# The HGRN2 scan's 64-token chunks joined two by two, and attention probabilities turned by transposes instead of diagonal products

### What does this kernel compute?

```python
def mixer_a(cols, cos, sin):                  # per group: banded softmax attention
    ...
    probs = jnp.exp(scores - lse[..., None])
    out = jnp.einsum('brhnqk,brhnkd->brhnqd', probs, vb)
    ...
def hgrn2_scan(q, z, v, lb):                  # CHUNK = 64
    f = lb + (1.0 - lb) * jax.nn.sigmoid(z)
    logf = jnp.log(f)
    k = (1.0 - lb) * jax.nn.sigmoid(-z)
    ...
    cum = jnp.cumsum(logf, axis=3)            # within a chunk
    total = cum[:, :, :, -1:, :]
    mid = cum[:, :, :, CHUNK // 2 - 1:CHUNK // 2, :]
    att = jnp.einsum('nbhtc,nbhsc->nbhts', q * jnp.exp(cum - mid), k * jnp.exp(mid - cum))
    att = jnp.where(tril, att, 0.0)
    o_intra = jnp.einsum('nbhts,nbhsv->nbhtv', att, v)
    q_dec = q * jnp.exp(cum)
    k_dec = k * jnp.exp(total - cum)
    chunk_decay = jnp.exp(total[:, :, :, 0, :])
    def step(state, inp):
        q_c, k_c, v_c, d_c = inp
        o_c = jnp.einsum('bhtc,bhcv->bhtv', q_c, state)
        state = d_c[..., None] * state + jnp.einsum('bhsc,bhsv->bhcv', k_c, v_c)
        return state, o_c
    ...
def reference(...):
    for i in range(2):
        proj = rms_norm(x, g_mix_pre[i]) @ w_in[i]
        # branches A (attention), B (HGRN2), C (short convolution), gated, merged, @ w_out, residual
        # then a dense SwiGLU (layer 0) or 8 experts (layer 1), then the per-layer embedding
```

### What does the change do?

The mask and the cumulative sum now run over 128 tokens, so that a block of 128 takes the place of a chunk. The scores of a block's first and second half against themselves are made as before; those of the second half against the first come from an extra 64x64 product of `h2` with itself, whose two halves hold the keys and the queries decayed to the border between them. One state per direction is left: the early block's keys and values give it, and the late block's queries read it. The state updates on VectorE and the copy of chunk decays go away, and half of the key transposes. The first score step stands after unit 14 (28) instead of 13 (27). In attention, VectorE multiplies the probabilities by the reciprocal sums in place, and TensorE turns them with transposes against the identity.

```diff
@@ -123,7 +123,7 @@
         A = {f"a{x}{g}": area(3 * g + j) for g in range(NG) for j, x in enumerate("qkv")}
         B = {"zf": area(9), "zb": area(10), "q": area(11), "inp": area(12), "gate": area(13)}
         hL, hC, h1, h2 = area(14), area(15), area(16), area(17)
-        kdT = area(18)
+        kdT = area(18, 512)
         attT = area(19)
...
-        HD_D, HD_L = 29, 73
-        HA_D, HA_L = 8, 19
-        HP_D, HP_L = 6, 14
+        HD_D, HD_L = 26, 67
+        HA_D, HA_L = 12, 27
+        HP_D, HP_L = 4, 10
...
+        def early(ap, d):
+
+            b = 0 if d == 0 else 1
+            return ap.rearrange("p (h b t) -> p h b t", h=NH, b=NT)[:, :, b, :]
+
+        def late(ap, d):
+
+            return early(ap, 1 - d)
+
+        def first_half(ap, d, blocks=NH * NT):
+
+            c = 0 if d == 0 else 1
+            return ap.rearrange("p (j c t) -> p j c t", j=blocks, c=2)[:, :, c, :]
+
+        def second_half(ap, d, blocks=NH * NT):
+
+            return first_half(ap, 1 - d, blocks)
 
...
                 if step == 2:
-                    act.wait_ge(h_dve, hdve(i, d, 8))
+                    act.wait_ge(h_dve, hdve(i, d, 9))
                     act.activation(h1, hL, ACT.Exp).then_inc(h_act, 1)
                     act.wait_ge(h_act, hact(i, d, 4))
                     act.activation(hL, hL, ACT.Exp, scale=-1.0).then_inc(h_act, 1)
                 if step == 3:
                     act.activation(h2, h2, ACT.Exp).then_inc(h_act, 1)
-                    act.activation(hC, hC, ACT.Exp).then_inc(h_act, 1)
+                    act.activation(late(hC, d), late(hC, d), ACT.Exp).then_inc(h_act, 1)
+                    for h in range(NH):
+                        act.activation(early(hC, d)[:, h, :], early(hC, d)[:, h, :], ACT.Exp, scale=-1.0,
+                                       bias=small[:, 32 + h:33 + h]).then_inc(h_act, 1)
                 if step == 4:
 
                     act.wait_ge(h_pe, hpe(i, d, 2))
-                    act.activation(kdT, ps[:, 2048:3072], ACT.Copy).then_inc(h_act, 1)
+                    act.activation(kdT, bank(4), ACT.Copy).then_inc(h_act, 1)
...
                 end, mid = (CH - 1, CH // 2 - 1) if d == 0 else (0, CH // 2)
+                total = P - 1 if d == 0 else 0
...
                     dve.tensor_tensor(chunked(hL), cv, cv[:, :, mid:mid + 1].to_broadcast([P, 16, CH]),
                                       ALU.subtract).then_inc(h_dve, 1)
-                    dve.tensor_tensor(chunked(h2), cv[:, :, end:end + 1].to_broadcast([P, 16, CH]), cv,
-                                      ALU.subtract).then_inc(h_dve, 1)
+                    edge = first_half(hC, d)[:, :, end:end + 1].to_broadcast([P, 8, CH])
+                    dve.tensor_tensor(first_half(h2, d), edge, first_half(hC, d), ALU.subtract).then_inc(h_dve, 1)
+                    dve.tensor_copy(small[:, 32:36].rearrange("p (h a) -> p h a", a=1),
+                                    early(hC, d)[:, :, total:total + 1])
+                    dve.tensor_tensor(second_half(h2, d), second_half(hC, d), edge, ALU.subtract).then_inc(h_dve, 1)
...
                 if step == 3:
-                    dve.wait_ge(h_act, hact(i, d, 7))
-                    dve.tensor_copy(small[:, 32:48].rearrange("p (c a) -> p c a", a=1),
-                                    chunked(hC)[:, :, end:end + 1]).then_inc(h_dve, 1)
+
+                    dve.wait_ge(h_act, hact(i, d, 6))
                     for h in range(NH):
-                        a = h2[:, S * h:S * h + S]
-                        dve.scalar_tensor_tensor(out=a, in0=z[:, S * h:S * h + S], scalar=oms[h], in1=a,
+                        a = first_half(h2[:, S * h:S * h + S], d, NT)
+                        dve.scalar_tensor_tensor(out=a, in0=first_half(z[:, S * h:S * h + S], d, NT), scalar=oms[h],
+                                                 in1=a, op0=ALU.mult, op1=ALU.mult).then_inc(h_dve, 1)
+                    dve.tensor_tensor(second_half(h2, d), second_half(h2, d), second_half(B["q"], d), ALU.mult)\
+                       .then_inc(h_dve, 1)
+                    dve.wait_ge(h_act, hact(i, d, 11))
+                    for h in range(NH):
+                        a = early(hC, d)[:, h, :]
+                        dve.scalar_tensor_tensor(out=a, in0=early(z, d)[:, h, :], scalar=oms[h], in1=a,
                                                  op0=ALU.mult, op1=ALU.mult).then_inc(h_dve, 1)
+                    dve.tensor_tensor(late(hC, d), late(hC, d), late(B["q"], d), ALU.mult).then_inc(h_dve, 1)
                 if step == 4:
-                    dve.wait_ge(h_dve, hdve(i, d, 14))
-                    dve.tensor_tensor(hC, hC, B["q"], ALU.mult).then_inc(h_dve, 1)
-                if step == 5:
                     dve.wait_ge(z_att, 2 * i + d + 1)
 
                     dve.wait_ge(h_pe, hpe(i, d, 1))
                     if d:
-                        dve.wait_ge(h_dve, hdve(i, 1, 19))
+                        dve.wait_ge(h_dve, hdve(i, 1, 24))
                     dve.copy_predicated(attT.rearrange("p (c t) -> p c t", t=P),
                                         causal[d].rearrange("p (a t) -> p a t", a=1).to_broadcast([P, 8, P]),
                                         ps[:, 2048:3072].rearrange("p (c t) -> p c t", t=P)).then_inc(h_dve, 1)
-                if step == 6:
+                if step == 5:
                     dve.wait_ge(h_pe, hpe(i, d, 3))
-                    dve.tensor_copy(hS, bank(4)).then_inc(h_dve, 1)
-                if step in (7, 8):
-
-                    c = step - 6
-                    if d:
-                        c = NCH - 1 - c
-                    dve.wait_ge(h_pe, hpe(i, d, step - 3))
-                    dve.wait_ge(h_dve, hdve(i, d, 21 + 4 * (step - 7)))
-                    for h in range(NH):
-                        a = hS[:, HD * h:HD * h + HD]
-                        dve.scalar_tensor_tensor(out=a, in0=a, scalar=small[:, 32 + NCH * h + c:33 + NCH * h + c],
-                                                 in1=ps[:, 2048 + HD * h:2048 + HD * h + HD],
-                                                 op0=ALU.mult, op1=ALU.add).then_inc(h_dve, 1)
+                    dve.tensor_copy(hS, bank(5)).then_inc(h_dve, 1)
...
-                    if nh:
-                        dve.wait_ge(at_t, 2 * nh)
                     for q in range(2):
-                        dve.tensor_scalar(adiag[:, P * q:P * q + P], ident, small[:, 22 + q:23 + q], None, ALU.mult)\
-                           .then_inc(at_dve, 1)
+                        a = aP[:, 512 * q:512 * q + 512]
+                        dve.tensor_scalar(a, a, small[:, 22 + q:23 + q], None, ALU.mult).then_inc(at_dve, 1)
...
             def h_step(i, d, step):
-                chunks = range(NCH) if d == 0 else range(NCH - 1, -1, -1)
                 v = B["inp"]
-
-                def inter(c):
-
-                    for h in range(NH):
-                        ins = pe.matmul(ps[:, 3072 + S * h + CH * c:3072 + S * h + CH * c + CH],
-                                        hS[:, HD * h:HD * h + HD], hC[:, S * h + CH * c:S * h + CH * c + CH],
-                                        start=False, stop=True, skip_group_check=True)
-                    return ins
-
-                def outer(c):
-
-                    p0, t = CH * (c % 2), c // 2
-                    for h in range(NH):
-                        ins = pe.matmul(bank(4)[:, HD * h:HD * h + HD],
-                                        kdT[p0:p0 + CH, 256 * h + P * t:256 * h + P * t + P],
-                                        v[p0:p0 + CH, 512 * t + HD * h:512 * t + HD * h + HD], start=True, stop=True)
-                    return ins
+                b_early, b_late = (0, 1) if d == 0 else (1, 0)
+                c0 = 0 if d == 0 else CH
 
                 if step == 1:
 
-                    pe.wait_ge(h_dve, hdve(i, d, 13))
+                    pe.wait_ge(h_dve, hdve(i, d, 19))
                     for j in range(NH * NT):
                         cols = slice(P * j, P * j + P)
-                        ins = pe.matmul(ps[:, 2048 + P * j:2048 + P * j + P], hL[:, cols], h1[:, cols],
-                                        start=True, stop=True)
+                        pe.matmul(ps[:, 2048 + P * j:2048 + P * j + P], hL[:, cols], h1[:, cols],
+                                  start=True, stop=True, skip_group_check=True)
+
+                        s0, t0 = P * j + c0, P * j + CH - c0
+                        ins = pe.matmul(ps[c0:c0 + CH, 2048 + t0:2048 + t0 + CH], h2[:, s0:s0 + CH],
+                                        h2[:, t0:t0 + CH], start=True, stop=True, skip_group_check=True)
                     ins.then_inc(h_pe, 1)
                 if step == 2:
-                    pe.wait_ge(h_dve, hdve(i, d, 20))
-                    for j in range(NH * NT):
-                        ins = pe.transpose(ps[:, 2048 + P * j:2048 + P * j + P], h2[:, P * j:P * j + P], ident)
```

(61 more changed lines are left out.)

### Where does the old version spend its time?

How to read it: one execution, slowest core, us unless ns; L and a number is a source line. 1 busy time by engine, 2 the same in 40 slices (tenths; PEclk the granted TensorE clock), 3 DMA queues, 4 the chain that set the end, 5 groups by cost and what they waited for, 6 DMA issues and landing times.

```text
span 2089.1 us, 31890 instructions
## 1 busy us (share of the span) xinstructions
PE 2021.8 (97%) x12043; PEld 1800.0 (86%) x12043; DVE 1565.1 (75%) x1651; ACT 1340.1 (64%) x1419; POOL 28.1 (1%) x40
## 2 busy tenths in 40 slices
PE   7999999999989999999699999999999999999996
PEld 7999999899969999999588888888888888888885
DVE  5568645645564667645599998999989899898985
ACT  5745444544455655444378787878878788787873
POOL 0000000000000000000100000000000000000000
PEclk9999999999998999999799999999999999999998
DMA  8445435455543545435389999999999999999980
GB/s 294 170 147 189 141 125 177 158 195 182 180 171 138 185 146 171 142 122 197 101 312 373 332 370 341 364 382 329 366 331 376 341 368 372 332 376 324 379 320 31
DMA packets 264484, 524.96 MB, mean 251 GB/s; under 512 B 9940, under 2 KB 12756, under 8 KB 264404
## 3 DMA queue, kind: packets, MB, share of 16 engines
q1 hardware_dynamic: 260948, 518.02, 69.8%
q10 hardware_dynamic: 3456, 5.80, 1.0%
HBM read 521.16 MB, written 1.05 MB: 250 GB/s over the span
## 4 chain that ended last, share of the span: by engine, by line
PE 77%; DVE 3%; ACT 1%; POOL 1%; issue 0%; DVEq 0%; ACTq 0%
PE ps L1355 24%; PE ps L1357 23%; PE ps L1356 23%; PE ps L1721 2%; PE ps L1763 1%; DVE x L812 0%; POOL small L1320 0%; PE ps L1738 0%; PE ps L1739 0%; DVE hT_lo L772 0%; DVE arena L764 0%; PE ps L1515 0%; PE ps L1549 0%; PE ps L1538 0%; DVE w_lo L754 0%
## 5 line engine op out<-in xcount | busy, mean ns | idle before, releaser
L754 DVE TENSOR_TENSOR w_lo<-raw,w_hi 128x1024 fp32r<-128x1024 f32 x982 | 1174.6, 1222 | 328.7 <-ACT w_hi L432 285.7
L432 ACT ACTIVATE w_hi<-raw 128x1024 fp32r<-128x1024 f32 x982 | 1024.5, 1059 | 338.7 <-PE ps L1357 329.5
L1355 PE MATMUL ps<-w_hi,br_hi 128*128 128x512 f32 x1512 | 595.8, 394 | 3.3 <-DVE br_lo L1215 2.5
L1357 PE MATMUL ps<-w_hi,br_lo 128*128 128x512 f32 x1512 | 590.7, 391 | 0.0
L1356 PE MATMUL ps<-w_lo,br_hi 128*128 128x512 f32 x1512 | 589.6, 390 | 0.0
L1355 PE MATMUL ps<-hT_hi,w_hi 128*128 128x256 f32 x1632 | 467.7, 287 | 7.3 <-DVE hT_lo L772 4.9
L1356 PE MATMUL ps<-hT_lo,w_hi 128*128 128x256 f32 x1632 | 463.3, 284 | 0.0
L1357 PE MATMUL ps<-hT_hi,w_lo 128*128 128x256 f32 x1632 | 463.3, 284 | 0.0
L1355 PEld LDWEIGHTS ps<-w_hi,br_hi 128*128 128x128 f32 x1512 | 284.6, 188 | 61.2 <-issue 2.6
L1357 PEld LDWEIGHTS ps<-w_hi,br_lo 128*128 128x128 f32 x1512 | 284.5, 188 | 60.8
L1356 PEld LDWEIGHTS ps<-w_lo,br_hi 128*128 128x128 f32 x1512 | 284.9, 188 | 57.4
(11 more groups left out here) (225 smaller groups left out, 1395.9 us busy)
## 6 DMA issues: line engine op xcount, KB each, us to landing
raw<-in_moe_w_gate_dram SPq DMA_DIRECT2D x112, 1024.0 KB, 6.6
raw<-in_moe_w_up_dram SPq DMA_DIRECT2D x112, 1024.0 KB, 6.8
raw<-in_moe_w_down_dram SPq DMA_DIRECT2D x112, 1024.0 KB, 6.7
raw<-in_w_in_dram SPq DMA_DIRECT2D x92, 1024.0 KB, 4.8
raw<-in_w_branch_dram SPq DMA_DIRECT2D x12, 1024.0 KB, 5.0
raw<-in_dense_w_gate_dram SPq DMA_DIRECT2D x11, 1024.0 KB, 5.0
raw<-in_dense_w_up_dram SPq DMA_DIRECT2D x11, 1024.0 KB, 5.0
raw<-in_dense_w_down_dram SPq DMA_DIRECT2D x11, 1024.0 KB, 5.0
```

The costliest lines, as they stand in the source:

```text
L432: act.activation(w_hi[:, k % NSPL, cols], raw[:, k % RING, cols], ACT.Copy).then_inc(hi_ready, 1)
L754: dve.tensor_tensor(w_lo[:, k % NSPL, cols], raw[:, k % RING, cols], w_hi[:, k % NSPL, cols].bitcast(F32), ALU.subtract).then_inc(lo_ready, 1)
L1355: pe.matmul(o, l_hi, r_hi_, start=start, stop=False, skip_group_check=True)
L1357: return pe.matmul(o, l_lo, r_hi_, start=False, stop=True, skip_group_check=True)
```

### How fast was the old version?

| | before |
|---|---|
| median of 3 runs | 2087.79 us |
| profiled execution: time, span | 2090.93 us, 2089.1 us |
| granted TensorE clock, mean | 0.982 |
| PE busy | 2021.8 us (97%), 12043 instructions |
| PEld busy | 1800.0 us (86%) |
| DVE busy | 1565.1 us (75%), 1651 instructions |
| ACT busy | 1340.1 us (64%), 1419 instructions |
| DMA | 524.96 MB, mean 251 GB/s |
| chain that ended last, by engine | PE 77%; DVE 3%; ACT 1%; POOL 1% |

### Faster or slower?

Faster: a run takes 0.7% less time than it did.

The changed kernel takes 2073.94 us, the median of four runs (2073.45 to 2076.84), against 2087.76 us (2087.41 to 2092.95): 13.8 us less, a ratio of 0.993 with a 95% interval of 0.9918 to 0.9942. The forecast was 2070 us with a range of 2063 to 2077.

A forecast was written before the change was run, and what follows sets the result against it. TensorE was taken to bound the mixer stages; 11 to 14.5 us from the scan and 6.8 from the probabilities made 18 to 21 us less, against a drain of perhaps 0.5 to 1 per direction: 2070 us, range 2063 to 2077.

The forecast's parts named there:

- drain: In the scan, 64-column cross products alternating with full ones may drain TensorE's array, costing perhaps 0.5 to 1 us a direction.
- score step: In each scan direction, eight full score products take 1.87 us and eight 64x64 cross products 1.0 to 1.9 us.
- Turning the probabilities in transposing mode: In attention, each of eight head steps takes 0.85 us where it took 1.70, so 6.8 us less.
- VectorE's longer scaling: In attention, VectorE scales 128x512 where it made 128x128 diagonals; with a unit's lead this stays hidden.
- no new wait appears: In the mixers, the condition under which a matmul removed from TensorE's order comes off the end; no size given.
- The joined scan: In the mixers, a direction falls from 10.65 to 7.0 to 7.95 us, 11 to 14.5 us less over four.
- The rest of a direction: In the scan: four transposes 0.43 us, eight value products 1.87, one state product about 0.95, one state read 0.93.
- The rival that did not come: In the scan, later score products starve weight splits; TensorE waits some 5 us per direction, giving 2090 us; slower had 0.02.

### Why was the prediction right, and where its terms were off?

The forecast (2070 us, range 2063 to 2077, faster with 0.94) held: the kernel went from 2087.76 to 2073.94 us, 13.8 us less. The main cause is the one that was named: TensorE sets the time of the mixer stages (busy 89.58 of 90 us in a stretch of the mixer, before and after), and the change takes TensorE time out of them. Between the same two of its rows, from the turn of the scan's input to the last value product of attention, each layer's mixer is 6.0 to 6.3 us shorter, 12.3 us in both. The forecast's terms gave 18 to 21 us of TensorE's work less 2 to 4 for a drain, so 14 to 19: the mixers gave less, and the time came out 3.9 us above the 2070, inside the range. What is missing is the score step, 4.8 us over the middle of its forecast, and a new wait of 2.0 us; the other steps came out about 2.2 us cheaper together.

- **Turning the probabilities in transposing mode: right in price.** Forecast were 0.85 us for the eight transposes of a head in place of 1.70 for eight fp32 products; they took 0.79. That is 0.91 x 8 = 7.3 us before the wait of the next point. With this part alone in the kernel before, the stretch from the norm's products to the last value product became 2.7 and 2.6 us shorter in the two layers, and the kernel took 2082.01 us against 2088.64.
- **VectorE's longer scaling "stays hidden" with a unit's lead: so it did, but the step that no new wait appears was wrong by 2.0 us.** In the second head of each layer TensorE arrives about 0.9 us earlier and then stands 1.0 us for the low part of a weight. ScalarE's chain there did not get shorter: it does the head's exponentials, loads a table (1.28 us), evacuates a gate half with a sigmoid (1.02), and only then copies the weights' high part, 3.00 us after the start of the second exponential before and after the change. VectorE idles 2.20 us for that copy, 2.60 before. The forecast had looked to VectorE's longer scaling (0.88 us in place of 0.48) and not to this chain; with the sigmoid of that gate half left out, and its table load with it, the wait vanished in both layers while the scaling stayed.
- **The joined scan: right in direction, its score step mis-sized.** The forecast gave the step 1.87 us for the full products, 1.0 to 1.9 for the cross products and 0.5 to 1 for draining, 3.4 to 4.8 together. It took 5.31. Compared with the middle, that is 1.2 us in each of four directions, 4.8 us. The term that failed is the drain: 0.5 to 1 us was forecast, and the alternation cost 5.31 - 2.95 = 2.36 us, while the cross products by themselves took 1.1 us, inside the forecast. With the same products grouped, full ones first, the step took 2.95 us; with the order kept but 128-column weights (which leaves part of the scores out) it took 3.48. So an alternation between the 128-column and the 64-column tile costs (5.31 - 2.95) / 14 = 0.17 us for each of the 14 further changes of tile, and not the arithmetic (a cross product is 0.13 us) nor the writing over of fresh columns. The Trainium skill, TensorEngine Tiling (Array Packing), "Key Properties", says "Changing tiling mode (not just tile) drains the TensorE"; the trace agrees that such a change costs time, 0.17 us each here.
- **The rest of a direction: a little better than forecast.** The transposes, value products, state product and its read took 0.35 + 2.60 + 0.81 = 3.76 us, for 4.2 in the sum. The scan's part is worth 3.4 to 3.6 us per layer (from the turn of its input to the norm's products: 174.9 to 171.3 and 174.6 to 171.2), where the sum gave 5.4 to 7.2 less the drain of 1 to 2.
- **The rival that did not come:** that the later score products behind a longer VectorE block make TensorE wait 5 us in each direction. The trace has no wait of TensorE around those steps, from 100 to 125 and from 190 to 205 us in layer 0, from 700 to 735 and from 800 to 815 us in layer 1.
- **What the end-to-end time adds.** The two profiled executions differ by 17.1 us, the medians by 13.8. Most of the surplus over 12.3 us lies in stages that the change doesn't touch: the experts took 1017.0 and 1013.2 us, with a mean granted clock of 0.85 and 0.88 in the 100 us from 970 us, around their start. Nothing shows it to be a merit of the change. Where the 1.5 us between 12.3 and the medians' 13.8 lie is not shown, as the median executions have no trace. In the same way grouping the cross products, which shortened both mixers by 4.2 us, gave only 2071.99 us: in that run the dense stage took 2.0 us and the experts 4.0 us more than in the changed kernel. Whether the grouping had a part in that is open, as all four of its executions had a mean clock of 0.982.

### What carries over to other kernels?

Alternating small products of different tile shapes on a full TensorE costs more than the products: group them by shape (2.95 us in place of 5.31 for the same sixteen products), or give the small one the full width (3.48 us) if its surplus output can be placed harmlessly, which in this kernel it was not. When a piece of the bounding engine's work between two waits is shortened, look at each place where it then arrives early, and price the slowest chain there on any engine, table loads included. Compare stages and not totals when a change is worth a few microseconds: a stage that nobody touched moved by 5 us here.

### What did the runs show of the hardware that was not expected?

The granted clock falls to its lower level (1.2 GHz, half of 2.4) in the sparse stretches of norms and routing, and the time at which the full clock is granted again is not the same in all profiled runs. Mean clocks by 10 us stretches were 0.50, 0.67, 0.65, 0.66, 1.00 from 1010 to 1060 us before, and 0.51, 0.66, 0.83, 1.00, 1.00 from 1000 to 1050 us in the changed kernel. In the first of these stretches, at the low level, TensorE was busy 4.1 us before and 6.0 in the changed kernel; in the last one ahead of a full clock, 8.7 us of 10 before and 7.5 in the changed kernel. Across the profiled runs of eight kernels the experts took 1012.2 to 1017.2 us and the dense stage 190.0 to 192.2. One kernel also differs by itself: the kernel before took 2086.42 to 2092.68 us in 13 executions on one chip, at mean clocks from 0.986 to 0.983. The Trainium skill, TensorE: Matmul & The Clock Gate, "What's actually happening", calls the gate's observation free-running and its effect on a kernel variable from run to run; the 13 executions agree with that, and the runs here don't tell what fixes it within one program.
